# Two thirds of the adaLN modulation moved from TensorE to VectorE

### What is the reference?

```python
ada = jax.nn.silu(c) @ w_ada[layer] + b_ada[layer]            # (1, 1024) @ (1024, 6144)
shift1, scale1, gate1, shift2, scale2, gate2 = jnp.split(ada[:, None, :], 6, axis=-1)
u = modulate(h, norm1_g[layer], shift1, scale1)               # the first part: shift1, scale1
proj = u @ w_in[layer]                                        # S5 input, q, k, v, indexer, gates
...
mixed = (jax.nn.sigmoid(g_ssm) * (y_ssm @ w_proj_ssm[layer])
         + jax.nn.sigmoid(g_attn) * (y_attn @ w_proj_attn[layer]))
h = h + gate1 * (mixed @ w_out[layer])                        # the second part: gate1, shift2
u2 = modulate(h, norm2_g[layer], shift2, scale2)              # the third part: scale2, gate2
h = h + gate2 * moe_ffn(u2, ...)
```

### What does the change do?

TensorE no longer multiplies pieces 4 to 11. `w_ada`'s parts two and three are loaded in 16 pieces of 1 MB (128 x 2048) by GpSimd's queue, into four buffers for the first four pieces and two buffers after them. VectorE multiplies each piece by its column of silu(c) and adds it up per partition: four pieces after the attention, one in each of the first four steps of the merge, eight after the fourth step. TensorE then sums over partitions with a matrix of ones (`ada_reduce`), part two within the four gate projections that stand between the merge's halves, part three after them. In the attention, the places of pieces 8 to 11 are taken by "f" steps: the first four of the eight matmuls of a later gate projection. The rows of parts two and three and the second load of `x` come later, and the stream slots are dealt out anew.

```diff
@@ -126,11 +126,11 @@
-    o = [("N", 0, 0, 1), ("N", 1, 0, 2), ("M", 0), ("M", 1), ("F", 0), ("X", 0), ("X", 1), ("A", 8)]
-    o += [("L", 0, 0), ("L", 1, 0), ("L", 1, 1), ("F", 1), ("V", 0, 0), ("N", 2, 0, 2), ("M", 2), ("F", 2), ("N", 2, 2, 4)]
-    o += [("V", 1, 0), ("V", 1, 1), ("F", 3), ("X", 2), ("A", 9), ("L", 2, 0), ("L", 2, 1), ("F", 4), ("V", 2, 0)]
+    o = [("N", 0, 0, 1), ("N", 1, 0, 2), ("M", 0), ("M", 1), ("F", 0), ("X", 0), ("X", 1), ("f", 1)]
+    o += [("L", 0, 0), ("F", 1), ("L", 1, 0), ("L", 1, 1), ("V", 0, 0), ("N", 2, 0, 2), ("M", 2), ("F", 2), ("N", 2, 2, 4)]
+    o += [("V", 1, 0), ("V", 1, 1), ("F", 3), ("X", 2), ("f", 4), ("L", 2, 0), ("F", 4), ("L", 2, 1), ("V", 2, 0)]
     o += [("L", 2, 2), ("N", 3, 0, 2), ("M", 3), ("V", 2, 1), ("V", 2, 2), ("F", 5), ("N", 3, 2, 4), ("F", 6), ("X", 3)]
-    o += [("A", 10), ("A", 11), ("L", 3, 0), ("L", 3, 1), ("F", 7), ("V", 3, 0), ("L", 3, 2), ("V", 3, 1), ("L", 3, 3)]
+    o += [("f", 7), ("L", 3, 0), ("F", 7), ("L", 3, 1), ("V", 3, 0), ("L", 3, 2), ("V", 3, 1), ("L", 3, 3)]
     return o + [("V", 3, 2), ("V", 3, 3)]
@@ -191,15 +191,13 @@
 def stream_items():
-    o = [("A", n) for n in range(4)] + [("ssm", 0), ("misc", 0), ("A", 4), ("qi", 0), ("gs", 0), ("A", 5)]
-    o += [("A", 6), ("q", 0), ("A", 7), ("ga", 0), ("A", 8), ("A", 9), ("gs", 1)]
-    o += [("A", 10), ("A", 11), ("glu", 0), ("pp", 0), ("ga", 1), ("pp", 1)]
-    o += [("out", 0), ("out", 1), ("sh", 0), ("shd", 0)]
+    o = [("A", n) for n in range(4)] + [("ssm", 0), ("misc", 0), ("qi", 0), ("gs", 0), ("q", 0), ("ga", 0), ("gs", 1)]
+    o += [("glu", 0), ("pp", 0), ("ga", 1), ("pp", 1), ("out", 0), ("out", 1), ("sh", 0), ("shd", 0)]
     return o
 ITEMS = {g: n for n, g in enumerate(stream_items())}
-STREAM_SLOT = [0, 1, 2, 0, 1, 2, 0, 1, 2, 0, 1, 0, 1, 2, 0, 1, 0, 1, 2, 1, 2, 0, 1, 2, 0, 1, 2]
+STREAM_SLOT = [(n + 2) % 3 for n in range(len(ITEMS))]
 LAST_USE = {("ssm", 0): ("ssm", 3), ("misc", 0): ("vwT", 0), ("qi", 0): ("qiT", 3), ("q", 0): ("qT", 3),
             ("glu", 0): ("glu", 3), ("out", 0): ("out", 3, 0), ("out", 1): ("out", 3, 1), ("sh", 0): ("sh", 3)}
 LAST_USE.update({(_n, _h): (_n if _n != "pp" else "ps", 4 * _h + 3) for _n in ("gs", "ga", "pp") for _h in range(2)})
@@ -238,7 +236,7 @@
         ut4 = a3(UB[:, :], TT)
         mixT = a3(UB[:, :], KD)
         vwT = ADA[0:72, 0:512]
-        ada_rows = [ADA[:, 2048:2560], ADA[:, 5120:5632], ADA[:, 5632:6144]]
+        ada_rows = [ADA[:, 2048:2560], ADA[:, 6144:6656], ADA[:, 6656:7168]]
         scT64 = ADA[0:NE, 1024:1536]
         u2t4 = a3(XT[:, :], TT)
         kT = sb("kT", [P, SEQ])
@@ -289,6 +287,8 @@
         Hw = H[:].rearrange("p t d -> p (t d)")
         COSb = [COS] + [Hw[:, 1024 * n:1024 * n + 512] for n in range(3)]
         SINb = [SIN] + [Hw[:, 1024 * n + 512:1024 * n + 1024] for n in range(3)]
+        part_sum = [None, ADA[:, 2048:4096], ADA[:, 4096:6144]]
+        ada_piece_of = [Hw[:, 0:2048], Hw[:, 2048:4096], UB[:, 0:2048], UB[:, 2048:4096]]
         lam, dtb, th, m8 = take(64), take(32), take(32), take(32)
         E9, A9, N9 = score[:, 0:288], score[:, 288:576], score[:, 576:864]
         fcol = [score[:, 864 + 32 * n:896 + 32 * n] for n in range(5)]
...
@@ -356,6 +357,10 @@
             n = ITEMS[g]
             eng.wait_ge(s_in[STREAM_SLOT[n]], in_value[g])
             return strm[STREAM_SLOT[n]]
+
+        def piece_buffer(n):
+
+            return n if n < 4 else n % 2
         def unused(eng, g):
@@ -531,17 +536,13 @@
                     for s in range(CH):
                         sp.dma_start(UB[0:NC, 512 * (7 - s):512 * (8 - s)],
                                      UD.rearrange("(c s) n -> c s n", s=CH)[:, s, :]).then_inc(S["u_chunks"], 16)
-                if g == ("A", 8):
-                    sp.wait_ge(S["rotated"], NQ)
+                if g == ("glu", 0):
                     taken(sp, ("y", NQ - 1))
                     bias_of_part(1)
                     bias_of_part(2)
-                    sp.dma_start(H[:], a["x"][0].rearrange("(t p) d -> p t d", p=P)).then_inc(S["x_in"], 16)
-                if g == ("A", 10):
-                    rows_of_part(1)
                 load(g)
-                if g == ("ga", 1):
-                    rows_of_part(2)
+                if g[0] == "out":
+                    rows_of_part(1 + g[1])
             def weights(w, e):
@@ -790,6 +791,17 @@
                                            pattern=[[-1, P]], channel_multiplier=1)
                 last.then_inc(S["dist"], 1)
+
+            pool.wait_ge(S["rotated"], NQ)
+            for n in range(16):
+                if n == 2:
+                    done(pool, ("yT", 3))
+                if n >= 4:
+                    pool.wait_ge(S["ada_added"], n - 3 if n < 6 else n - 1)
+                b = piece_buffer(n)
+                pool.dma_start(ada_piece_of[b], wada_k[:, n % KD, 2048 * (1 + n // KD):2048 * (2 + n // KD)]).then_inc(piece_in[b], 16)
+            pool.wait_ge(S["ada_added"], 16)
+            pool.dma_start(H[:], a["x"][0].rearrange("(t p) d -> p t d", p=P)).then_inc(S["x_again"], 16)
             for t in range(TT):
                 pool.wait_ge(S["u2_tile"], t + 1)
@@ -1132,7 +1144,7 @@
             def ada_row(part):
                 dve.wait_ge(b_in[part], 64)
-                dve.wait_ge(S["ada_sum"], 4 * (part + 1))
+                dve.wait_ge(S["ada_sum"], 4 + part)
                 V.tensor_tensor(ada_rows[part], ada_rows[part], ps[5][:, :], ALU.add).then_inc(S["ada_row"], 1)
             def rms_scale(c, count):
@@ -1246,7 +1258,17 @@
                     index_scores(q + 1)
             top_k(1, 0, 16)
             top_k(2, 0, 16)
-            ada_row(1)
+
+            def ada_pieces(n0, n1):
+
+                for n in range(n0, n1):
+                    b, part, k = piece_buffer(n), 1 + n // KD, n % KD
+                    dve.wait_ge(piece_in[b], 16 * (1 if n < 4 else n // 2))
+                    if k == 0:
+                        ins = V.tensor_scalar(part_sum[part], ada_piece_of[b], csil[:, 0:1], None, ALU.mult)
+                    else:
+                        ins = V.scalar_tensor_tensor(part_sum[part], ada_piece_of[b], csil[:, k:k + 1], part_sum[part], ALU.mult, ALU.add)
+                    signal(ins, "ada_added", n + 1)
             def mask(i):
@@ -1325,6 +1347,7 @@
             for s in range(4):
                 masked(3, s)
             attended(3)
+            ada_pieces(0, 4)
             for m in range(4):
@@ -1332,7 +1355,6 @@
                 done(dve, ("glu", 3))
                 V.tensor_tensor(y2T[:, m, :].rearrange("p (c t) -> p t c", t=CH), a3(yT[:, m, :], CH), a3(eb[m], CH),
                                 ALU.mult).then_inc(S["y2_ok"], 1)
-            ada_row(2)
             dve.wait_ge(S["gates_ok"], 1)
             for d in range(KD):
                 taken(dve, ("ga", d))
@@ -1341,11 +1363,18 @@
                 b = done(dve, ("ps", d))
                 out(V.tensor_tensor(tmpv, b[:], (sgb, sgb2)[d // 4][:, d % 4], ALU.mult), ("ps", d))
                 signal(V.tensor_tensor(mixT[:, d], mixT[:, d], tmpv, ALU.add), "mixed", d + 1)
+                if d < 4:
+                    ada_pieces(4 + d, 5 + d)
+                if d == 3:
+                    ada_pieces(8, 12)
+                    ada_row(1)
+                    ada_pieces(12, 16)
+                    ada_row(2)
             dve.wait_ge(S["norm_in"], 16)
             dve.wait_ge(S["ada_in"], 16 * 4)
             link(V.scalar_tensor_tensor(ADA[:, 4 * DM:5 * DM], ADA[:, 4 * DM:5 * DM], 1.0, GB[:], ALU.add, ALU.mult))
-            dve.wait_ge(S["x_in"], 32)
+            dve.wait_ge(S["x_again"], 16)
             for t in range(TT):
                 for n in range(2):
                     b = done(dve, ("out", t, n))
@@ -1652,13 +1681,19 @@
                 w = a3(arrived(pe, ("A", n)), 2)
                 if n == 0:
                     pe.wait_ge(S["c_silu"], 1)
-                elif j == 0:
-                    pe.wait_ge(S["ada_row"], part)
                 for k in range(2):
                     col = csil[:, 2 * j + k:2 * j + k + 1].broadcast_to((P, 32))
                     for q in range(4):
                         ins = mm(ps[5][32 * q:32 * (q + 1), :], col, w[:, k, 512 * q:512 * (q + 1)],
                                  start=(j == 0 and k == 0), stop=(j == 3 and k == 1))
+                ins.then_inc(S["ada_sum"], 1)
+
+            def ada_reduce(part):
+
+                pe.wait_ge(S["ada_row"], part)
+                pe.wait_ge(S["ada_added"], KD * part)
+                for q in range(4):
+                    ins = mm(ps[5][32 * q:32 * (q + 1), :], ones[:, 0:32], part_sum[part][:, 512 * q:512 * (q + 1)], start=True, stop=True)
                 ins.then_inc(S["ada_sum"], 1)
             def transposed_rows(name, t, src):
@@ -1698,8 +1733,6 @@
                 end(ins)
             def s5_apply(q):
-                if 1 <= q < 3:
-                    ada_piece(4 + q)
```

(32 more changed lines are left out.)

### What did one profiled run look like?

How to read it: one execution, slowest core, us unless ns; L and a number is a source line. 1 busy time by engine, 2 the same in 40 slices (tenths; PEclk the granted TensorE clock), 3 DMA queues, 4 the chain that set the end, 5 groups by cost and what they waited for, 6 DMA issues and landing times.

```text
span 1204.7 us, 14773 instructions
## 1 busy us (share of the span) xinstructions
PE 1121.7 (93%) x5570; PEld 492.9 (41%) x5571; DVE 525.7 (44%) x1143; ACT 180.6 (15%) x385; POOL 234.2 (19%) x245
## 2 busy tenths in 40 slices
PE   4799899989999999999899999999998999997967
PEld 1345456443333444444333443444443343343322
DVE  0296766987833113446523233333333233232236
ACT  6212323240223000120000000000000000000001
POOL 6866492000000000020011111111111111111100
PEclk9999988999999999999999999999999999998989
DMA  9860530450341322027899999999999999998678
GB/s 343 219 208 24 179 108 16 157 210 31 140 175 51 124 88 70 39 76 291 350 407 423 415 418 415 410 420 419 418 421 406 406 420 391 412 387 365 251 304 334
DMA packets 87032, 323.45 MB, mean 268 GB/s; under 512 B 29400, under 2 KB 32472, under 8 KB 57264
## 3 DMA queue, kind: packets, MB, share of 16 engines
q1 hardware_dynamic: 67072, 282.93, 59.4%
q0 software_dynamic: 13488, 36.23, 7.7%
q10 hardware_dynamic: 6400, 3.33, 1.1%
HBM read 305.53 MB, written 28.33 MB: 277 GB/s over the span
## 4 chain that ended last, share of the span: by engine, by line
PE 62%; DMA 23%; DVE 10%; issue 2%; SPq 2%; ACT 1%; ACTq 0%; POOL 0%; DVEq 0%; POOLq 0%
PE ps L1641 18%; PE ps L2025 12%; PE ps L2054 5%; DMA ring<-in_w_exp_up 5%; DMA XT<-u_rows,idx 5%; PE ps L1900 5%; PE ps L1992 5%; PE ps L1614 4%; DMA ADA<-in_w_exp_down 3%; DMA ring<-in_w_exp_down 3%; PE ps L1761 2%; DMA XT<-expert_rows 2%; PE ps L2036 2%; DMA ADA<-in_w_exp_up 2%; DMA ring<-in_w_ada 2%
## 5 line engine op out<-in xcount | busy, mean ns | idle before, releaser
L2025 PE MATMUL ps<-ring,XT 128*32 128x512 f32 (+1 forms) x1152 | 218.2, 606 | 10.8 <-DMA ADA<-in_w_exp_up 6.5
L1641 PE MATMUL ps<-uTs,ring 128*128 128x512 f32 (+1 forms) x416 | 185.5, 602 | 1.3 <-DVE sm L1267 1.3
L1473 DVE TENSOR_TENSOR uTs<-uTs,ps 128x256 f32<-128x256 f32 x44 | 18.5, 421 | 256.1 <-ACT uTs L1083 256.1
L1641 PEld LDWEIGHTS ps<-uTs,ring 128*128 128x128 f32 (+1 forms) x416 | 77.9, 191 | 100.6 <-issue 100.1
L822 POOL DMA_INDIRECT XT<-u_rows,idx x45 | 45.8, 1019 | 360.8 <-DVE idx L1462 342.1
L2054 PE MATMUL ps<-ring,uTs 128*32 128x512 f32 (+1 forms) x576 | 109.1, 596 | 3.9 <-DVE uTs L1477 2.3
L1521 DVE SCALAR_TENSOR_TENSOR uTs<-ps,gat,ADA 128x512 f32<-128x512 f32 x88 | 62.0, 746 | 113.8 <-PE ps L2054 79.2
L2025 PEld LDWEIGHTS ps<-ring,XT 128*32 128x32 f32 (+1 forms) x1152 | 63.5, 120 | 115.6 <-issue 112.7
L1083 ACT ACTIVATE uTs<-ps 128x256 f32<-128x256 f32 x44 | 16.9, 385 | 479.5 <-PE ps L2025 332.0
L2025 PE MATMUL ps<-ADA,XT 128*32 128x512 f32 (+1 forms) x320 | 87.7, 604 | 0.0
L1992 PE MATMUL ps<-ring,XT 128*128 128x512 f32 x192 | 84.4, 592 | 0.0
(11 more groups left out here) (356 smaller groups left out, 1380.3 us busy)
## 6 DMA issues: line engine op xcount, KB each, us to landing
ring<-in_w_exp_gate SPq DMA_DIRECT2D x52, 1024.0 KB, 14.7
ring<-in_w_exp_up SPq DMA_DIRECT2D x52, 1024.0 KB, 21.6
ring<-in_w_exp_down SPq DMA_DIRECT2D x52, 1024.0 KB, 23.5
ring<-in_w_ada SPq DMA_DIRECT2D x12, 2048.0 KB, 11.5
ring<-in_w_in SPq DMA_DIRECT2D x7, 2048.0 KB, 8.8
ADA<-in_w_exp_gate SPq DMA_DIRECT2D x12, 1024.0 KB, 16.1
ADA<-in_w_exp_up SPq DMA_DIRECT2D x12, 1024.0 KB, 22.7
ADA<-in_w_exp_down SPq DMA_DIRECT2D x12, 1024.0 KB, 24.3
```

The lines of the kernel that those rows point to most:

```text
L1641: ins = mm(b[0:rows_, 0:cols], l, r, start=(k == 0), stop=(k == len(chunks) - 1))
L2025: ins = mm(a3(ps[0][c, :], 2), xgT[par][:, k, c], wgu[r][:, k], start=(k == 0), stop=(k == KD - 1))
```

### How fast was the old version?

| what | value |
|---|---|
| time, median of 3 runs (lowest to highest) | 1207.03 us (1206.59 to 1209.61) |
| the profiled execution: its span | 1204.7 us |
| PE (TensorE matmul) busy | 1121.7 us (93%) |
| DVE (VectorE) busy | 525.7 us (44%) |
| POOL (GpSimd) busy | 234.2 us (19%) |
| TensorE's granted clock, 118 to 145, 145 to 170, 170 to 211 us | 0.94, 0.90, 0.85 |
| busy of PE and DVE, 244 to 277 us | 27.62 and 24.44 of 33 us |
| busy of PE and DVE, 277 to 317 us | 39.61 and 36.80 of 40 us |
| busy of PE and DVE, 383 to 412 us | 28.83 and 8.83 of 29 us |
| busy of PE and DVE, 412 to 440 us | 28.00 and 0.69 of 28 us |

### What was predicted before the run?

Up to about 460 us the chain of waits was taken to run mostly through TensorE. 16 us off less 10 added gives 6 us off 1207.03: 1201 us, between 1189 and 1209 us.

### Did it help?

New time over old: 1.0084, so slower.

| what | before | with the change |
|---|---|---|
| time, median of 4 runs (lowest to highest) | 1207.12 us (1206.59 to 1209.61) | 1218.07 us (1213.43 to 1220.02) |
| ratio, 95% interval | | 1.0084 (1.0068 to 1.0101): slower |
| the profiled execution: its span | 1204.7 us | 1218.3 us |
| VectorE busy | 525.7 us | 564.8 us |
| DMA on software queues, share of 16 engines | 7.7% | 11.8% |

A forecast was written before the change was run, and what follows sets the result against it.

The forecast's parts named there:

- 10 are added: Gate projections and reductions: wait for the last piece 7 us, lower clock 1 us, two short reductions 1.8 us.
- TensorE waits for the last one some 7 us: End of the four gate projections: last of eight pieces comes late, TensorE stands some 7 us.
- a cycle of load and sum of 8.3 us for two pieces: Last eight pieces, two buffers: two pieces need about 8.3 us, eight 33 us, against 28.2 us of gate projections.
- The clock term of 1 us: After the wait for the last piece: TensorE may come back at a lower clock, for 1 us.
- The two reductions: TensorE's sums for parts two and three: the two short reductions add 1.8 us.
- together 16 us come off: Chain up to the attention's end: removed matmul pieces, first half gate and shorter transfer wait take off 16 us.
- its two pieces: Scan: two removed pieces of 3.13 and 3.57 us in the chain; of 6.7 us about 4 count.
- a collision of transfers: Scan: 10.82 us transfer into the ring ran beside two 2 MB piece loads; with one left, 3 us come off.
- The piece ahead of the attention: Just ahead of the attention: one removed matmul piece in the chain, 1.85 us.
- the first half gate: Attention, under a VectorE wait: half gate put there takes 3.5 us out of the 7.06 us gate projection.
- the pair of pieces late in it: Late in the attention: two removed matmul pieces in the chain, 3.57 us together.
- The case named as the strongest way to slower: Second reduction: GpSimd's queue loads take 9 us each, TensorE waits 20 us, time ends at 1214 us.

### Why was the prediction wrong?

The prediction was 1201 us, faster; the kernel took 1218 us, slower.

**The main cause: TensorE waited 13.3 us for the last piece of part three.** The eight last pieces of 1 MB had two buffers, so a load could start only when the piece two before it had been summed. On the chain of waits stood five sums of 2.36 us and four loads of 6.32, 4.92, 5.21 and 10.52 us. TensorE ended its four gate projections at 430.78 us, and its second reduction started at 444.05 us. With five buffers instead of two and nothing else of the work changed, the wait was gone and the kernel took 1203.5 us, 14.6 us less than the change and 0.43% (0.30 to 0.57%) less than before. VectorE's sums were the same there, so the 35.5 us added to VectorE (14 sums of 2.35 us and two of 1.28 us) are not the cause, and neither is GpSimd's queue as such: with five buffers it moved more in the stretch just ahead (294 instead of 182 GB/s over all queues).

The prediction was a sum: 16 us come off, 10 are added. In the traces 5.4 came off before the glu, 17.3 were added between the glu and the output projection, and 1.6 after it. Both terms of the sum failed.

**The first step that failed: "TensorE waits for the last one some 7 us".** The mechanism was right and named in the prediction, with a cycle of load and sum of 8.3 us for two pieces. The size was wrong: the wait was 13.3 us. Three of the four cycles took 9.1, 7.7 and 8.0 us, but the last load took 10.52 us and made its cycle 13.3 us. The four together took 38 us instead of 33; the rest of the miss, some 1.5 us, lies in the late start, which the prediction named without a figure. With the load of the second half of the output weights moved away from it the last load took 8.10 us and TensorE waited 11.4 us; the time stayed at 1218.3 us. So that collision made up about 2 us of the wait; why the load still took 8 us there isn't separated. The clock term of 1 us held: the reduction after the wait took 1.93 us, that without a wait 1.06 us. The two reductions cost 1.0 and 1.9 us, together 2.9, where the prediction had 1.8 and 1 for the clock.

**The step that failed most: "together 16 us come off".** By the start of the glu, 5.4 us had come off (365.20 to 359.82 us); the prediction missed more here, 10.6 us, than in the wait. In three further traces with the same work up to the glu, but for eight matmuls in one, it started at 358.73 to 360.36 us, so the figure carries about a microsecond of scatter.

- The scan was to bring 4 us from its two pieces and 3 us from a collision of transfers; at its end 1.4 us were off (211.44 to 210.07 us). The collision's 3 us came: the wait for the 10.82 us transfer left the chain, and the first quarter's output matmuls started at 129.01 instead of 131.97 us. The pieces' 4 us did not. Without their pieces the second and third quarter took 19.36 and 20.47 us, against 18.55 and 20.18 before. The pieces had run while the granted clock was low (3.13 and 3.57 us, where the one ahead of the attention took 1.85); without them the work behind ran at the low clock: in the second quarter 16 small matmul records took 3.60 instead of 1.93 us, the gate projection 8.35 instead of 7.06 us, and the granted clock over the quarter was 0.80 against 0.93. With such matmuls put back, but not their loads, the quarters took 19.03 and 20.34 us, no longer than without, and the clock in the second was 0.91. So 3.1 and 3.6 us in the chain of waits were worth nothing there.
- The piece ahead of the attention was counted with its full 1.85 us. When VectorE found its first maximum there, 2.2 us had come off (244.49 to 242.26 us), 1.4 of them by the scan, so the piece brought about 0.9.
- The attention was to bring 7.1 us, 3.5 by the first half gate (four of a gate projection's eight matmuls, put where a piece had stood) and 3.6 by the pair of pieces late in it. It brought 3.2 (120.71 to 117.56 us). The first half gate did its part: 3.9 us came off the stretch up to VectorE's work on the third tile. The second, 3.44 us, was put at no cost, but it came onto the chain in a stretch that VectorE had set before, and that stretch grew by 2.5 us. The pair's stretch shrank by 1.8 us and not 3.6: TensorE had waited 4.7 us for VectorE just ahead of it (0.5 before), and its granted clock in the 8 us behind that wait was 0.79 (1.00 before). With the half gates left out the attention took 118.96 us. That is 1.4 us more than with the change, but within the 117.56 to 119.56 us of four traces that have them, so they were worth about 1.4 us at most.

**What was right.** VectorE's sums took 2.35 us each, where 2.3 were estimated, and the first eight cost nothing beside the glu and the branch projections (TensorE's one long wait from 378 to 475 us was that of 13.3 us). The case named as the strongest way to slower, TensorE waiting for loads at the second reduction, is what happened, though with loads of 5 to 10.5 us and not 9 us each, and with a wait of 13.3 us and not 20.

### What carries over to other kernels?

When work is taken from a busy engine and given to a chain of load, sum, load, reckon that chain from where it starts to where its result is wanted, with the slowest load of it and not the median, and let enough buffers run ahead: here three more buffers were worth 14.6 us. Work that stands in the chain of waits just after a wait and ran at the low granted clock may not be worth its length: in the scan here the next work ran at the low clock instead. A filler put into idle time of one engine gains only until the chain has moved onto the engine that is filled: here the first half gate brought 3.9 us and the second cost 2.5.

### What did the hardware show?

With two buffers a 1 MB load landed in 5.1 us (median) and the DMA moved 182 GB/s from 378 to 406 us; with five, loads took 6.1 to 9.0 us (medians by buffer) and the DMA moved 294 GB/s there. With more loads in flight each was slower, and together they moved more. Beside a 2 MB load and broadcast rows one load took 10.52 us, and 8.10 us with the 2 MB load moved away.

From 365 us on GpSimd issued each load of a piece in 0.53 us, but one in 1.15 us: that one started at 406.26 us, while VectorE ran its 1.28 us multiply of one tensor by a scalar (from 406.00 us). The traces of the four experiments show the same, 1.15 us for the issue at this multiply. That the one held up the other isn't shown.

From 434 to 446 us, with the end of a wait of 13.3 us in it, TensorE's granted clock was 0.50, its lower level of 1.2 GHz, and the reduction of eight records behind the wait took 1.93 us; with no wait, in the run with five buffers, it took 1.00 us. The Trainium skill ("TensorE: Matmul & The Clock Gate", section "HAM oscillation — how this bites in real kernels") describes such a return to half clock by waits for loads between bursts of matmuls, and the trace agrees. A burst of wide matmuls put in at the low clock can cost nothing, as it did in the scan; the prediction had not reckoned with that.

The kernel's times also spread more with the change: 1213.43 to 1220.02 us against 1206.59 to 1209.61 before. Which part of that comes from the loads wasn't separated.
